# A decoder block with a routed mixture of experts: earlier loads for the third weight slot, 64-row gate products, another tail, and expert rows transposed into two banks

**Trace summary.** One profiled execution on the slowest core, in us unless ns is written; L12 is line 12 of the kernel. 1 busy time (PEld: TensorE's weight loads), 2 busy tenths in 40 slices (PEclk: granted clock), 3 DMA queues, 4 the chain that ended last, 5 costly groups with the idle time before them and its releaser, 6 DMA issues.

```text
span 705.5 us, 9513 instructions
## 1 busy us (share of the span) xinstructions
PE 660.8 (94%) x3065; PEld 442.5 (63%) x3066; DVE 348.9 (49%) x641; ACT 282.4 (40%) x373; POOL 95.7 (14%) x151
## 2 busy tenths in 40 slices
PE   5999999999999999999989999999978799987995
PEld 4788778787887878788743444444433234446884
DVE  4553664656646556563677233332422223467564
ACT  7432558475574755652202122121221111245454
POOL 3000020220202202030011221112211111120000
PEclk9999999999999999999999999999999899998998
DMA  9423232333333332839229999999999999936002
GB/s 305 123 84 111 68 103 75 89 89 89 89 89 89 89 89 89 323 103 353 95 90 417 408 415 414 416 416 416 419 416 417 417 416 416 374 142 254 1 21 99
DMA packets 76306, 157.49 MB, mean 223 GB/s; under 512 B 6811, under 2 KB 49443, under 8 KB 68096
## 3 DMA queue, kind: packets, MB, share of 16 engines
q1 hardware_dynamic: 69584, 145.82, 54.8%
q0 software_dynamic: 6128, 9.35, 4.0%
q10 hardware_dynamic: 576, 2.10, 0.7%
HBM read 155.41 MB, written 14.16 MB: 240 GB/s over the span
## 4 chain that ended last, share of the span: by engine, by line
PE 85%; DMA 4%; DVE 4%; ACT 3%; SPq 2%; issue 2%; DVEq 0%
PE bank L1395 17%; PE bank L1219 17%; PE bank L1221 17%; PE bank L1220 17%; PE bank L1411 9%; DMA w<-in_expert_w_dram 4%; PE bank L1376 2%; ACT gate_hi L682 1%; PE bank L1269 1%; PE bank L1275 1%; PE bank L1270 1%; SPq L289 1%; ACT hidT L669 1%; PE bank L1402 1%; DMA x_res<-in_x_dram 1%
## 5 line engine op out<-in xcount | busy, mean ns | idle before, releaser
L1395 PE MATMUL bank<-w,gT 128*64 128x512 f32 x608 | 138.3, 607 | 10.8 <-DMA w<-in_expert_w_dram 10.8
L1219 PE MATMUL bank<-hT_hi,w_hi 128*128 128x512 f32 x320 | 128.7, 402 | 0.0
L1221 PE MATMUL bank<-hT_hi,w_lo 128*128 128x512 f32 x320 | 124.7, 390 | 0.0
L1220 PE MATMUL bank<-hT_lo,w_hi 128*128 128x512 f32 x320 | 124.5, 389 | 0.0
L1395 PEld LDWEIGHTS bank<-w,gT 128*64 128x64 f32 x608 | 51.1, 140 | 94.8 <-issue 80.7
L784 DVE TENSOR_TENSOR w_lo<-raw,w_hi 128x1024 fp32r<-128x1024 f32 x56 | 69.0, 1238 | 52.1 <-ACT w_hi L579 37.2
L1411 PE MATMUL bank<-w,hidT 128*64 128x512 f32 x304 | 69.4, 597 | 5.5 <-ACT hidT L669 5.4
L1062 DVE TENSOR_TENSOR hid<-sil,bank 128x256 f32<-128x256 f32 x19 | 8.0, 422 | 132.6 <-ACT sil L667 132.6
L1220 PEld LDWEIGHTS bank<-hT_lo,w_hi 128*128 128x128 f32 x320 | 60.1, 188 | 14.0 <-issue 1.9
L1219 PEld LDWEIGHTS bank<-hT_hi,w_hi 128*128 128x128 f32 x320 | 60.1, 188 | 13.8 <-issue 1.9
L1221 PEld LDWEIGHTS bank<-hT_hi,w_lo 128*128 128x128 f32 x320 | 60.1, 188 | 12.8
(11 more groups left out here) (265 smaller groups left out, 1013.3 us busy)
## 6 DMA issues: line engine op xcount, KB each, us to landing
w<-in_expert_w_dram SPq DMA_DIRECT2D x96, 1024.0 KB, 18.5
raw<-in_w_in_dram SPq DMA_DIRECT2D x48, 512.0 KB, 3.7
raw<-in_w_out_dram SPq DMA_DIRECT2D x8, 512.0 KB, 4.4
gate_raw<-in_ple_gate_w_dram SPq DMA_DIRECT2D x4, 1024.0 KB, 21.1
yg<-y_rows SPq DMA_DIRECT2D x8, 512.0 KB, 7.2
x_res<-in_x_dram SPq DMA_DIRECT2D x4, 512.0 KB, 5.1
n_rows<-n ACTq DMA_DIRECT2D x4, 512.0 KB, 2.7
out_dram<-o_sb SPq DMA_DIRECT2D x4, 512.0 KB, 2.6
```

The costliest lines, as they stand in the source:

```text
L1219: mm(dst, hi_s, hi_m, start=start, stop=False)
L1220: mm(dst, hi_s, lo_m, start=False, stop=False)
L1221: return mm(dst, lo_s, hi_m, start=False, stop=stop)
L1395: last = mm(bank[0][rows[e], :], gT[:, k, rows[e]], w13[s][e][:, :, k, :], start=(k == 0), stop=(k == NK - 1))
```

**Timings so far.**

| | before |
|---|---|
| median of 3 runs | 705.67 us |
| the profiled execution's own time | 707.22 us |
| its span | 705.5 us |
| mean granted TensorE clock | 0.982 |
| TensorE busy | 660.8 us (94%) |
| VectorE busy | 348.9 us (49%) |
| ScalarE busy | 282.4 us (40%) |
| GpSimd busy | 95.7 us (14%) |

**Task.**

```python
h = rmsnorm(x, mix_norm)
z_lru, z_gate, z_sgu, z_merge = split(h @ w_in)
xa = causal_depthwise_conv(z_lru, conv_w, conv_b)
r = sigmoid(einsum('bshi,hij->bshj', xb, w_a) + b_a)      # xb: xa in 16 blocks of 64
i = sigmoid(einsum('bshi,hij->bshj', xb, w_i) + b_i)
log_a = -8 * r * softplus(-lam)                           # a = exp(log_a)
u = sqrt(-expm1(2 * log_a)) * (i * xa)
y_a = scan(h = a * h + u) * gelu(z_gate)
y_b = spatial_gating(gelu(z_sgu), ...)
x = x + (sigmoid(m_a) * y_a + sigmoid(m_b) * y_b) @ w_out
h = rmsnorm(x, ffn_norm)
# router: best of 4 groups, two of its 8 experts (32 experts, 1024 -> 256 -> 1024)
hid = silu(h @ w1[e]) * (h @ w3[e])
x = x + sum(gate[e] * (hid @ w2[e]))
g = sigmoid(rmsnorm(x, ple_norm) @ ple_gate_w)
x = x + g * (p @ ple_up_w)
return rmsnorm(x, final_norm)
```

**Modification.**

- The four loads of the third slot's up weights are issued when the output products are done, ahead of the wait for the router and the stores of n2; each store of n2 has a semaphore of its own, and the gathered rows lie at another place.
- The gates' weights are kept as 64-row blocks; each gate product uses 64 rows of the array and its own bank, and the sigmoids run on 64 partitions each, four in place of two.
- One clock-keeping product before the first job in place of two, and ahead of the third sum of indices.
- A job's hidden rows are transposed into banks 3 and 5, copied half by half, and the down products wait half by half.
- Tail: p is transposed and split before the last two pairs; two gate splits more run before the last pair; the norm's gain is folded into the gate weights; ScalarE copies the products of p between the splits; the experts' first rows are loaded, added, transposed and split by halves; the last chunk's norm and store run by halves.

Cut to its core:

```diff
-        N_MID = NPK
+        MID_HIGH, MID_LOW = NPK + 2, NPK + 2
...
             for i in (4, 5):
                 load(2, i)
             sp.wait_ge(wout_done, NC)
+            for i in range(4):
+                load(2, i)
             sp.wait_ge(lgT_done, 2)
-            sp.wait_ge(n2_stored, 16 * NC)
+            for c in range(NC):
+                sp.wait_ge(n2_stored[c], 16)
             sp.wait_ge(rows_loaded, 16)
             for i in (4, 5):
                 load(0, i)
-            for i in range(4):
-                load(2, i)
             for i in (4, 5):
                 load(1, i)
             sp.dma_start(up_raw[:], ple_up).then_inc(up_loaded, 16)
...
             for q in range(4):
                 sp.dma_start(gate_raw[:, 2 * q:2 * q + 2, :], ple_gate[:, 2 * q:2 * q + 2, :]).then_inc(gate_loaded[q], 16)
             jobs = sp.value_load(job_at_i[0:1, PAIRS:PAIRS + 1], min_val=PAIRS, max_val=MAX_JOBS)
-            sp.wait_ge(y_free, jobs + START)
+            sp.wait_ge(y_stored, jobs * 16)
             sp.wait_ge(down1_done, jobs)
-            for c in range(NC):
+            for h, landed in enumerate((yg_first, yg_loaded[0])):
+                cs = slice(HALF * h, HALF * (h + 1))
+                for t in range(2):
+                    sp.dma_start(yg[0][t][:, cs], y_rows[T * t:T * t + P, cs]).then_inc(landed, 16)
+            for c in range(1, NC):
                 for t in range(2):
                     sp.dma_start(yg[c][t][:], y_rows[T * t + P * c:T * t + P * (c + 1), :]).then_inc(yg_loaded[c], 16)
             sp.dma_start(fn_b[:], A["final_norm"][None, :].broadcast_to((P, D))).then_inc(fn_loaded, 16)
-            for c in range(NC):
+            for c in range(NC - 1):
                 sp.wait_ge(out_ready, c + 1)
                 sp.dma_start(out[0, c * P:(c + 1) * P, :], o_sb[c][:]).then_inc(stored, 16)
-            sp.wait_ge(stored, 16 * NC)
+            for j in range(2):
+                cs = slice(HALF * j, HALF * (j + 1))
+                sp.wait_ge(out_ready, NC + j)
+                sp.dma_start(out[0, T - P:T, cs], o_sb[NC - 1][:, cs]).then_inc(stored, 16)
+            sp.wait_ge(stored, 16 * (NC + 1))
...
-            nc.gpsimd.memset(wa_bd[:], 0.0).then_inc(zeroed, 1)
-            nc.gpsimd.memset(wi_bd[:], 0.0).then_inc(zeroed, 1)
-            pool.wait_ge(zeroed, 3)
             pool.wait_ge(x_T, NC)
-            for dst, src in ((wa_bd, A["lru_wa"]), (wi_bd, A["lru_wi"])):
+            for i, src in enumerate((A["lru_wa"], A["lru_wi"])):
                 w = src[0].rearrange("(b two) i j -> two i b j", two=2)
                 for h in range(2):
-                    pool.dma_start(dst[h * HB:(h + 1) * HB, :, h * HB:(h + 1) * HB], w[h]).then_inc(lruw_loaded, 16)
+                    to = (i + h) % 2
+                    pool.dma_start(w_ai[h * HB:(h + 1) * HB, :, to * HB:(to + 1) * HB], w[h]).then_inc(lruw_loaded, 16)
...
-                pool.wait_ge(gates_done, b + START)
+                pool.wait_ge(gates_done, b * 2 + START)
                 pool.wait_ge(root_ready, b + START)
                 pool.wait_ge(sp_params, b + START)
                 nc.gpsimd.tensor_copy(st_par[:], par[:, :, bass.ds(b, 1)].rearrange("p a b -> p (a b)")).then_inc(staged, 1)
-                nc.gpsimd.tensor_copy(st_wa[:], wa_bd[:, bass.ds(b, 1), :].rearrange("p a b -> p (a b)")).then_inc(staged, 1)
-                nc.gpsimd.tensor_copy(st_wi[:], wi_bd[:, bass.ds(b, 1), :].rearrange("p a b -> p (a b)")).then_inc(staged, 1)
+                nc.gpsimd.tensor_copy(st_ai[:], w_ai[:, bass.ds(b, 1), :].rearrange("p a b -> p (a b)")).then_inc(staged, 1)
...
-            pool.wait_ge(n2_stored, 16 * NC)
+            pool.wait_ge(n2_stored[0], 16)
             nc.gpsimd.memset(rows_sb[:], 0.0).then_inc(rows_cleared, 1)
+            for c in range(1, NC):
+                pool.wait_ge(n2_stored[c], 16)
             for g in range(2):
                 pool.wait_ge(idx_ready, g + 1)
...
-                act.wait_ge(staged, b * 3 + 3)
-                act.wait_ge(gates_done, b + 1 + START)
-                nc.scalar.activation(tmp["r"][:], bank[5][:], ACT.Sigmoid, bias=par_of("lru_ba")).then_inc(ri_sig, 1)
-                nc.scalar.activation(tmp["i"][:], bank[6][:], ACT.Sigmoid, bias=par_of("lru_bi")).then_inc(ri_sig, 1)
-                act.wait_ge(ri_sig, b * 2 + 1 + START)
+                act.wait_ge(staged, b * 2 + 2)
+                act.wait_ge(gates_done, b * 2 + 2 + START)
+                lower, upper_half = slice(0, HB), slice(HB, P)
+                ba, bi = (st_par[:, pi[n]:pi[n] + 1] for n in ("lru_ba", "lru_bi"))
+                for dst, bias, flip in ((tmp["r"], ba, 0), (tmp["i"], bi, 1)):
+                    for h, rows in enumerate((lower, upper_half)):
+                        src = bank[5 + h][(lower, upper_half)[(h + flip) % 2], :]
+                        nc.scalar.activation(dst[rows, :], src, ACT.Sigmoid, bias=bias[rows, :]).then_inc(ri_sig, 1)
+                act.wait_ge(ri_sig, b * 4 + 2 + START)
...
-                act.wait_ge(hidT_done, g + 1 + START)
-                nc.scalar.activation(hidT[:].rearrange("p c n -> p (c n)"), bank[3][:, 0:F], ACT.Copy).then_inc(hidT_ready, 1)
+                for f in range(FC):
+                    act.wait_ge(hidT_done, g * FC + f + 1 + START)
+                    nc.scalar.activation(hidT[:, f, :], bank[3 + 2 * f][:, 0:P], ACT.Copy).then_inc(hidT_ready, 1)
...
-                    nc.scalar.activation(gate_hi[:, k, :], gate_raw[:, k, :], ACT.Copy).then_inc(ple_hi, 1)
-
+                    nc.scalar.activation(gate_hi[:, k, :], gate_raw[:, k, :], ACT.Copy,
+                                         scale=par[:, pi["ple_norm"], k:k + 1]).then_inc(ple_hi, 1)
...
+            def high_p(k):
+
+                act.wait_ge(p_T, k + 1)
+                nc.scalar.activation(pT_hi[:, k, :], bank[5][:], ACT.Copy).then_inc(pT_hi_ready, 1)
+
+            next_pair = act.value_load(job_at_i[0:1, PAIRS - 2:PAIRS - 1], min_val=PAIRS - 2, max_val=MAX_JOBS)
+            with act.Fori(0, next_pair) as g:
+                job(g)
+            high_p(0)
             last_pair = act.value_load(job_at_i[0:1, PAIRS - 1:PAIRS], min_val=PAIRS - 1, max_val=MAX_JOBS)
-            with act.Fori(0, last_pair) as g:
+            with act.Fori(next_pair, last_pair) as g:
                 job(g)
+            high_p(1)
 
             act.wait_ge(down1_done, last_pair)
-            for i in range(N_MID):
+            for i in range(MID_HIGH):
                 split_high_ple(i)
             jobs = act.value_load(job_at_i[0:1, PAIRS:PAIRS + 1], min_val=PAIRS, max_val=MAX_JOBS)
             with act.Fori(last_pair, jobs) as g:
                 job(g)
-            act.wait_ge(p_T, 1)
-            for k in range(NPK):
-                nc.scalar.activation(pT_hi[:, k, :], bank[4 + k][:], ACT.Copy).then_inc(pT_hi_ready, 1)
-            for i in range(N_MID, N_PLE):
+
+            def copy_pu(c):
+
+                act.wait_ge(pu_done, c + 1)
+                for j in range(2):
+                    nc.scalar.activation(pu[:, c, HALF * j:HALF * (j + 1)], bank[2 * (c % 2) + j][:], ACT.Copy).then_inc(pu_ready, 1)
+
+            split_high_ple(MID_HIGH)
+            split_high_ple(MID_HIGH + 1)
+            copy_pu(0)
+            for i in range(MID_HIGH + 2, N_PLE):
                 split_high_ple(i)
+            copy_pu(1)
+            copy_pu(2)
+            copy_pu(3)
 
...
-                act.wait_ge(h3_ready, 2 * c + 2)
+                if c == 0:
+                    act.wait_ge(rows_loaded, jobs * 16 + 32)
                 if c >= 2:
                     act.wait_ge(gate_done, 2 * (c - 1))
-                nc.scalar.activation(h3T_hi[c % 2][:], h3[:], ACT.Copy).then_inc(h3T_hi_ready, 1)
+                for h in range(2):
+                    act.wait_ge(x2_T, 2 * c + h + 1)
+                    nc.scalar.activation(h3T_hi[c % 2][:, 4 * h:4 * h + 4, :].rearrange("p k t -> p (k t)"), bank[6 + h][:],
+                                         ACT.Copy).then_inc(h3T_hi_ready, 1)
...
+                    if c == NC - 1 and j == 1:
+                        act.wait_ge(x3_ready, 2 * c + 1)
+                        act.wait_ge(squares3, NC)
+                        act.wait_ge(squares4, c)
+                        nc.scalar.activation(junk3[:, 0:HALF], x[:, c, 0:HALF], ACT.Square, accum_out=stat[:, 61:62]).then_inc(squares4, 1)
...
+                if c == NC - 1:
+                    act.wait_ge(squares4, c + 1)
+                    nc.scalar.activation(junk3[:, HALF:D], x[:, c, HALF:D], ACT.Square, accum_out=stat[:, 47:48]).then_inc(squares4, 1)
+                    act.wait_ge(squares4, c + 2)
+                    act.wait_ge(half_square, 1)
+                    nc.scalar.activation(stat[:, 51:52], stat[:, 47:48], ACT.Sqrt, bias=stat[:, 62:63],
+                                         scale=1.0 / D).then_inc(std4_ready, 1)
+                    return
...
 
```

(164 more changed lines are left out.)

2 lines of the change are left out of this document (removed).

**Effect.** Run time went down by 1.4%.

| | before | after |
|---|---|---|
| median | 706.17 us (4 runs, 705.38 to 708.87) | 697.75 us (4 runs, 696.33 to 698.14) |
| ratio to before | | 0.986 (95% interval 0.983 to 0.989) |
| profiled execution's span | 705.5 us | 694.6 us |
| mean granted TensorE clock | 0.982 | 0.984 |
| TensorE busy | 660.8 us | 655.7 us |

The account below looks back on a forecast made before the run. TensorE was taken to bound the kernel nearly everywhere, meeting a full DMA stream in the expert stage, with short waits in the tail. Sum: 705.7 - 6.9 (gates) - 3 (stream, filler) - 1.4 (jobs) - 6 (tail) = 688.4 us, range 682.5 to 694.5.

Parts of the forecast that it names:

- picture of the weight stream: Expert stage: after the change the load queue runs dry ten microseconds sooner and idles until the same slot release.
- The early loads: Expert weights: moving 4 MB earlier gains the stream 2 us, as later loads still wait for the first pair's second job.
- The clock filler: Ahead of the first job: the shortened filler gains 1 us.
- The gates: Recurrence gates: two 64-row products run together into two banks, gaining 0.86 us a block, 6.9 us in eight.
- What the prediction said of ScalarE: Gates: ScalarE pays two more sigmoids a block, into slack.
- The jobs behind the last stall: Hidden rows copied by halves take up to 0.3 us from each job; five jobs after the last weight stall keep 1.4 us.
- The tail: Behind the last job: shorter waits, rows loaded by halves, shorter last norm and store; 6 us together.
- The two waits it named: Tail: the 2.2 us wait for pT_lo goes with the step before it; 3.8 us before the gate products becomes about 1.5.

**Why the prediction was wrong.**

The prediction said 688.4 us, range 682.5 to 694.5; the kernel took 697.75 us. The direction held, and so did its picture of the weight stream, but three terms of its sum were too large and one too small. The main cause of the measured gain is the rebuilt tail: from the end of the last job to the end of the span 68.6 us in place of 77.5 us, of which the work moved ahead into the last jobs costs most of 2.9 us again; with the old tail put back the kernel took 705.17 us. The 64-row gates add 3.3 to 3.9 us. The early loads, the most visible edit, bring nothing that the times show.

- **The early loads: mechanism right, size too large.** The prediction said that the weight stream would run dry sooner and idle until the first pair's second job gives its slot back, and gave it 2 us, with 1 us more for the shorter clock filler. The stream did run dry, at 381 us, and idled until 389.86 us. TensorE waited 10.8 us for expert weights, as before; from the issue of the loads that had waited for that slot to the end of the last such wait it is 168.2 us in place of 169.3 us, so this half of the term was 1 us and not 2 (0.6 us against the kernel with the loads put back). With the loads put back where they had been the kernel took 697.40 us, the same time. With the pairs in another order, in which the first has one job, the same edit was worth 9.5 us (699.43 against 708.93 us).
- **The clock filler: the failed half of that term.** A clock filler is a product whose result nobody uses, made to keep TensorE busy. The prediction took 1 us off for leaving out one of the two ahead of the first job. Counted from the output products' end, the first job started only 0.2 us sooner: TensorE stood idle for 1.7 us ahead of it, was then granted 0.61 of its clock over the next 4.4 us, and the job's up products took 8.78 us in place of 7.02 us. The slot on which the stream waited came free 47.9 us behind the output products in place of 46.6 us: 1.3 us lost in place of 1 us gained. With filler and splits put back, the job's up products took 7.02 us and the stretch from the output products up to the last stall's end was 0.9 us shorter. That the missing product alone decides the clock is not shown: with one product left and the gates at full height, the first job followed the same 1.7 us of idle time and ran at the full clock.
- **The gates: 6.9 us forecast, 3.9 us in the traces.** The prediction took two 64-row products to cost as much as one full-height product, from the experts' products of 64 columns, of which two run at a time. The 64-row products do run together, but each of the two halves of a float32 product takes 0.53 us in place of 0.43 us: 0.2 of the missing 0.4 us a block. The rest lies between these products and their full-height neighbours. The gates' period fell by 0.48 us in place of 0.86 us, and with the gates at full height the kernel took 701.00 us. The Trainium skill says that a change of tiling mode drains TensorE (TensorEngine Tiling (Array Packing), Tiling Modes). The trace is in line with it, as no weight load runs in the 0.35 us ahead of the pair's first one and in the 0.76 us behind its last one, but no run varied the number of such changes. What the prediction said of ScalarE, that two more sigmoids a block fall into slack, held: TensorE was busy for 205.96 of the 206.00 us from 72 to 278 us.
- **The jobs behind the last stall: 1.4 us gain forecast, 2.9 us lost.** The copy of a job's transposed hidden rows by halves gave 0.14 us a job (12.41 in place of 12.55 us) and not 0.3 us, as from the up products' end to the down products' start it is 1.92 us in place of 2.03 us: the sum of indices now ends last there. The prediction overlooked what is moved into this stretch: transposes of p add 0.7 us to each of two jobs, and the gate splits that ScalarE now runs before the last job wait for a load until 617.43 us, so that TensorE waits 1.6 us for that job's hidden rows. The first job of the stretch was also 0.4 us slower at its up products (9.75 in place of 9.32 us). With the old tail put back, and so none of this work moved, the stretch took 65.0 us, as before the change.
- **The tail: 6 us forecast, 8.9 us measured.** The two waits it named went much as it said (3.2 us behind the last job gone, 3.8 us before the gate products down to 1.0 us in place of 1.5 us). With them the stage up to the gate products took 14.7 us in place of 21.1 us; the last norm and store took 7.3 us in place of 8.2 us. The prediction left out the clock: TensorE was granted its full clock in the stage of the gate products, where it had 0.96 of it, and the same 216 records took 46.6 us in place of 48.2 us. In every trace with the new tail that stage ran at the full clock, and in the two with the old tail at 0.96 and 0.97. That the clock followed from the shorter waits is read from these traces and was not tried by itself.

By the traces the sum was too large by 3.0 us for the gates, 3.3 us for stream and filler and 4.3 us for the last jobs, and too small by 2.9 us for the tail and 1.3 us for the start, 6.4 us in all; the forecast's span would have been 688.2 us, the profiled one was 694.6 us. The miss in the times is 9.4 us; the other 3 us are the spread between executions, as the profiled one of the kernel before was 1.5 us slower than the 705.7 us that the sum starts from, and the profiled one after was 1.4 us faster than its median.

The splits ahead of the last job bring nothing: with them (and the filler) put back the jobs ended 2.5 us sooner, but VectorE then had six splits in place of four ahead of the first rows of the tail, and the kernel took 696.96 us, 0.8 us less than with them ahead.

**What to carry to other kernels.**

An earlier load shortens a stall only if the loads behind it can follow: look for what releases the next buffer, and if the queue runs dry before that, the time is decided by the release and its order, not by the load. Price a small product in another tiling together with its neighbours: here half of the 0.4 us a block that the gain fell short by lay between it and them. Before a filler or a wait is taken out next to a stretch bound by TensorE, read the granted clock of the stretch behind it, and in more than one trace: one kernel with the same idle time ahead had the full clock there and five had not.

**What the runs showed of the hardware.**

- Two 64-row products of 512 columns of float32, started together into two banks, start within 0.01 us of each other, and the next product starts 1.06 us behind them. From the start of the last product before the gates to that of the third behind them it is 1.94 us, with two full-height products in the kernel before 2.40 us.
- After an idle time of 1.7 us at the first job, and of 5.1 us at the last weight stall, TensorE ran at a lower granted clock (0.61 on average from 368.6 to 373.0 us, between its levels of 1.2 GHz and 2.4 GHz), and the same 32 records of up products took 8.78 and 9.75 us in place of 6.87 us. The second stall cost its own length and 2.9 us behind it. The lower clock behind the first is not certain: of six traces with 1.7 us of idle time there, five had 8.70 to 8.79 us for these records and one 7.02 us, at a granted clock of 1.00.
- The spread of the runs of one kernel differs: 697.20 to 697.92 us with the loads put back, 701.64 to 705.91 us with the old tail, 705.67 to 710.60 us for 13 runs of the kernel before. With the old tail the six runs at a mean granted clock of 0.974 took 704.96 us or more, the four at 0.977 to 0.983 took 703.55 us or less. What makes the clock differ was not tried.
